# 24 matmuls of a tile of ones ahead of the first operands of a hybrid decoder layer

## The chip, the cores and the metric

The kernel runs as one program on the 8 cores of one Trainium2 chip. Each core computes 64 of the 512 output tokens. The metric is the device time of the slowest core, in microseconds; lower is better.

## What is computed

One decoder layer on x (1, 512, 2048) in float32. Two groups share one input projection: attention with forget gates (8 heads of 128) and a gated linear recurrence (RG-LRU, 1024 channels). Both are normed, gated and go through one output projection; the residual and a last RMSNorm follow.

```python
h = _rmsnorm(x, norm_g[l])
proj = jnp.einsum('bsd,dn->bsn', h, w_in[l])
q, k, v, f_logit, z_attn, x_lru, z_lru = jnp.split(proj, SPLITS, axis=-1)
log_f = jax.nn.log_sigmoid((f_logit + b_f[l]).astype(jnp.float32))
attn = _forgetting_attention(q, k, v, log_f)            # reshaped to heads
attn = _rmsnorm(attn, attn_norm_g[l]) * jax.nn.silu(z_attn)
u = _causal_depthwise_conv(x_lru, conv_w[l], conv_b[l])
lru = _rg_lru(u, w_rg[l], b_rg[l], w_ig[l], b_ig[l], lru_lambda[l])
lru = _rmsnorm(lru, lru_norm_g[l]) * jax.nn.silu(z_lru)
mixed = jnp.concatenate([attn, lru], axis=-1)
x = x + jnp.einsum('bsm,md->bsd', mixed, w_out[l])
return _rmsnorm(x, final_norm_g)
```

## The kernel before

Every core streams all weights, 80 MB, through a ring of tiles of 128 partitions by 1024 columns (512 KB each) and works on them with TensorE. The order of the tiles is one list, `UNITS` (L80 to L97); SyncE issues a load for each in that order (L352 to L372), and before each it waits until the former user of the slot is done. The first stage takes eight rounds: for s = 0 to 7 the tiles x s, XA s, Q 2s and Q 2s+1, with one small tile (own) in round 0. The ring has 8 slots in this stage, two rounds.

The recurrence's input x_lru is wanted for all 512 tokens on every core and to full precision, so x and its weights are split into a high and a low part, and each product is three matmuls (`three`, L384): high by high, high by low, low by high. A step `x_step("XA", s)` (L389) is 2 x 4 x 3 = 24 matmuls with 512 columns. ScalarE makes the high part of a tile when it has landed (`split_hi`, L663), VectorE the low part (`lo_part`, L1016: L1023 for x, L1031 for weights), and `x_step` waits for both x's and the weight's (L393, L394). The query projection is wanted for the core's own 64 tokens only; it is computed in float32 straight from the landed tile (`own_step`, L409, matmuls at L414), and its end frees the tile's slot. The loads of the next Q tiles wait for that, and the loads of x and XA behind them in SyncE's list wait with them.

After the eighth round come the sum of squares (L445), the forget gates (L452, L453, bank 7), the second half of x_lru (XB), the gates, keys, scores, values and the two output projections (L618), nearly all with TensorE at work.

At the start GpSimd makes the constants (L890 to L919). The tile `ones` (128x128 float32) is written at L895. The semaphore `zeroed` is raised by four instructions, the last of which is the iota at L899. TensorE's program begins at L436 with a wait for the low part of x 0; `x_step("XA", 0)` repeats this wait at L393. Nothing else stands in TensorE's queue ahead of it. Bank 7 of PSUM is first used at L452.

Of the kernel before, what the change touches and what calls it, by code (L numbers as in the profile page):

```python
# [28 lines left out]
P = 128  # L29
# [31 lines left out]
RAW_LAST = 8  # L61
SPLIT = 4
AHEAD = 4
OL_EARLY = 14
PROBS_AFTER = 11
OUT_BANK = {"OL": (4, 0), "OA": (3, 1)}
# [13 lines left out]
def stream():  # L80
# [7 lines left out]
    for k in range(KC):  # L88
        units += [("KT", k), ("ZA", k - 1) if k else ("ZL", KC - 1)]
    units += [("ZA", KC - 1)] + [("OL", i) for i in range(OL_EARLY)] + [("xn", 0), ("xn", 1)]  # L90
    for k in range(KC):
        units += [("V", k)] + [("xn", k + 2)] * (k + 2 < KC)
    units += [("OL", i) for i in range(OL_EARLY, 16)] + [("OA", i) for i in range(16)]
    return units
# [3 lines left out]
AT = {unit: n for n, unit in enumerate(UNITS)}  # L98
# [44 lines left out]
def hybrid_layer(nc, args):  # L143
    with ExitStack() as ctx:
# [11 lines left out]
        def own(name, shape, dt=F32):  # L156
            return sb(name, shape, region(4 * int(np.prod(shape[1:]))), dt)

        def sem(name):
            return ctx.enter_context(nc.semaphore(name))  # L160
# [73 lines left out]
        ones = own("ones", [P, P])  # L234
# [27 lines left out]
        bank = ctx.enter_context(nc.psum_tensor("bank", [P, 8, S], F32))  # L262
# [5 lines left out]
        zeroed, consts_made, masks_made = sem("zeroed"), sem("consts_made"), sem("masks_made")  # L268
# [39 lines left out]
        def lo_ready(n):  # L308

            return lo_ready_dve, LO_COUNT[n]  # L310
# [72 lines left out]
        def _(pe):  # L383
# [34 lines left out]
            def turn(src, b, done):  # L418

                for c in range(TT):  # L420
                    mm = nc.tensor.transpose(bank[:, b, c * P:(c + 1) * P], src[:, c * P:(c + 1) * P], ident[:])
                mm.then_inc(done, 1)
# [10 lines left out]
                three(bank[:, b, :], gate_hl[:, 0, c], gate_hl[:, 1, c], u_hl[:, 0, :], u_hl[:, 1, :],  # L433
                      True, True).then_inc(gates_done, 1)

            pe.wait_ge(*lo_ready(AT["x", 0]))  # L436
            for s in range(8):
                x_step("XA", s)
                if s == 0:
# [11 lines left out]
            for k in range(KC):  # L451
                nc.tensor.matmul(bank[0:2 * NH, 7, :], wf_hl[:, k, :], xT_hi[:, k, :], start=k == 0, stop=False)  # L452
                mm = nc.tensor.matmul(bank[0:2 * NH, 7, :], wf_hl[:, k, :], xT_lo[:, k, :], start=False,  # L453
                                      stop=k == KC - 1)
# [104 lines left out]
            for h in range(NH):  # L559
                for rows in ROWS:  # L560
                    mm = nc.tensor.matmul(bank[rows, 3, 0:2], sq_own[:, h, :], ones[:, 0:2], start=h == 0,
                                          stop=h == NH - 1)
# [6 lines left out]
            def turn_probs():  # L569

                pe.wait_ge(probs_ready, 1)
                pe.wait_ge(qk_split, KC)
                pe.wait_ge(L_var, 1)
                for b, quarters in ((6, (0,)), (7, (1, 3)), (3, (2,))):
                    for i in quarters:
                        for j in range(i, TT):
                            at = PT_AT[i] % 512 + (j - i) * P
                            mm = nc.tensor.transpose(bank[:, b, at:at + P],
                                                     probs[:, TRI[j] + i * P:TRI[j] + (i + 1) * P], ident[:])
                    mm.then_inc(probs_turned, 1)  # L580

            def weigh(k):

                n = AT["xn", k]
                pe.wait_ge(*lo_ready(n))
                if k == 0:
                    pe.wait_ge(pT_split, 3)
                if k >= 2:
                    pe.wait_ge(G_ready, k - 1)
                hi, lo = unit_hi_lo(n)  # L590
                dst = bank[:, 6 + k % 2, :].rearrange("p (h j r) -> p j h r", j=TT, h=NH)
                for i in range(TT):
                    c = slice(i * P, (i + 1) * P)
                    rows = slice(PT_AT[i], PT_AT[i] + (TT - i) * P)
                    p_hi, p_lo = (t[:, rows].rearrange("p (j h r) -> p j h r", h=NH, r=RUN) for t in (pT_hi, pT_lo))
                    mm = three(dst[:, i:, :, :], hi[:, c], lo[:, c], p_hi, p_lo, i == 0, i == TT - 1)
                mm.then_inc(unit_used, 1)
# [14 lines left out]
            def out_step(kind, i):  # L612

                n = AT[kind, i]
                half, k = divmod(i, NH)
                pe.wait_ge(raw_loaded[SLOT[n]], 16 * LOADS[n])
                for g, rows in enumerate(ROWS):
                    mm = nc.tensor.matmul(bank[rows, OUT_BANK[kind][half], :],  # L618
                                          (mixL if kind == "OL" else mixA)[:, k, :],
                                          raw(n)[:, g * S:(g + 1) * S], start=k == 0, stop=k == NH - 1)  # L620
                mm.then_inc(whole_used, 1)
# [8 lines left out]
            turn_probs()  # L630
            for i in range(PROBS_AFTER, OL_EARLY):
                out_step("OL", i)
# [4 lines left out]
            for k in range(KC):  # L637
                values(k)
                if k + 2 < KC:
                    weigh(k + 2)  # L640
            out_step("OL", OL_EARLY)

            pe.wait_ge(v_copied, 1)
            turn(v_out, 6, v_turned)
            out_step("OL", OL_EARLY + 1)
            pe.wait_ge(A_mixed, 1)
# [12 lines left out]
        def _(act):  # L659
# [32 lines left out]
            def early(n):  # L692

                if n == 3:
                    act.wait_ge(wf_loaded, 16)
                    activate(wf_hl[:, :, 0:NH], wf_raw[:], ACT.Copy).then_inc(wf_hi_ready, 1)
                if n == 8:
                    act.dma_start(x_own[:], args["x_own"]).then_inc(x_own_loaded, 16)
                if n == 16:
                    act.wait_ge(x_own_loaded, 16)  # L700
                    activate(x_own_sq[:], x_own[:], ACT.Square, accum_out=rstd_own[:]).then_inc(own_squared, 1)
                if n == 18:
                    act.wait_ge(own_var, 1)
                    activate(rstd_own[:], rstd_own[:], ACT.Sqrt).then_inc(own_std, 1)
# [40 lines left out]
            def z_sigmoid(done, b, dst, sig):  # L745
                act.wait_ge(done, 1)
                activate(by_rows(dst[:]), turned(b), ACT.Sigmoid).then_inc(sig, 1)
# [15 lines left out]
            def after(kind, i):  # L763
# [75 lines left out]
                if (kind, i) == ("OL", 2):  # L839

                    act.dma_start(x_res[:].rearrange("p a c -> p (a c)"), args["x_res"]).then_inc(late_loaded, 16)
                    for g, rows in enumerate(ROWS):
                        act.dma_start(gain_out[rows].rearrange("p a c -> p (a c)"),
                                      args["gain_out"][g].partition_broadcast(OWN)).then_inc(late_loaded, 16)
                if (kind, i) == ("OL", OL_EARLY - 1):
                    z_sigmoid(zA_turned, 5, zs_A, zA_sig)
# [19 lines left out]
            def square_y(half):  # L866
                act.wait_ge(out_added, half + 1)
                if half:
                    act.wait_ge(y_squared, 1)
                else:  # L870
                    act.wait_ge(A_squared, 1)
                activate(junk[:], y[:, half, :], ACT.Square, accum_out=ms_y[:, half:half + 1]).then_inc(y_squared, 1)

            for n in range(len(UNITS) + AHEAD):
                if n < len(UNITS):
                    split_hi(n)
                    early(n)
                if n >= AHEAD:
                    after(*UNITS[n - AHEAD])
            square_y(1)  # L880
# [8 lines left out]
        def _(pool):  # L889
# [76 lines left out]
            def after(kind, i):  # L966
                if (kind, i) == ("gA", 0):
                    u_lo(0)
                if (kind, i) in GATES_A:
                    t = GATES_A.index((kind, i))  # L970
                    if t < GROUP - 1:
                        u_lo(t + 1)
                    gate_input(t)
                if (kind, i) in DECAYS_A:
                    square_decay(DECAYS_A.index((kind, i)))
                if kind == "ZA" and 6 <= i < 10:
                    square_decay(i - 2)
                if (kind, i) == ("ZL", 10):
                    for t in range(GROUP):
                        drive(t)  # L980
                if (kind, i) == ("ZL", 12):
                    for t in range(GROUP):
                        mask_h(t)
                if (kind, i) == ("ZA", 1):
                    u_lo(GROUP)
                if (kind, i) in GATES_B:
                    t = GATES_B[kind, i]
                    if t + 1 < 2 * GROUP:
                        u_lo(t + 1)
                    gate_input(t)  # L990
                if (kind, i) in (("ZA", 10), ("ZA", 11)):
                    drive(2 * i - 16)
                    drive(2 * i - 15)
                if (kind, i) == ("ZA", 12):
                    for t in range(GROUP, 2 * GROUP):
                        mask_h(t)
                if kind == "OA" and i == NH + 1:

                    pool.wait_ge(late_loaded, 3 * 16)
                    pool.wait_ge(y_squared, 1)  # L1000
                    nc.gpsimd.tensor_tensor(y[:, 0, :], y[:, 0, :], gain_out[:, 0, :], ALU.mult).then_inc(y_gained, 1)  # L1001

            for n in range(AT["Q", 15] + 1, len(UNITS) + AHEAD):
                after(*UNITS[n - AHEAD])


        @block.vector
        def _(dve):
# [313 lines left out]

            for n in range(len(UNITS) + AHEAD):
                if n < len(UNITS):
# [78 lines left out]
```

## Time and profile before

| | us |
|---|---|
| median of 3 runs | 350.84 |
| the three runs | 330.6, 350.84, 350.9 |
| profiled execution, its own time | 332.6 |
| its span, slowest core (core 2) | 330.9 |
| spans of the eight cores | 327.7, 328.7, 330.9, 329.3, 329.4, 327.1, 327.7, 328.2 |
| TensorE busy with matmuls on core 2 | 306.2 (93%) |
| VectorE, ScalarE, GpSimd busy on core 2 | 161.4, 123.7, 113.7 |
| HBM traffic | 80 MB at 242 GB/s on the mean |

The profile is of one execution. Busy times of TensorE come from pipelined matmuls that overlap, so the distance from one start to the next tells more of its rate than the length of one. The column of the granted clock reads 1.00 also before the clock's first record; in that stretch the distance between matmuls is the thing to read. A wait is shown as idle time before an instruction, with what ended it.

### The profile page before, as it was taken

The page shows a single profiled execution, that of the slowest core. Times are in us where ns is not written, and L with a number is a line of the kernel's source. Part 1 is how long each engine was busy: PE and PEld are TensorE (multiplying, and loading weights), DVE is VectorE, ACT ScalarE, POOL GpSimd, SP SyncE. Part 2 cuts the span into 40 slices and gives each one's busy share as a digit, 9 for nine tenths or more (in the row PEclk, how much of TensorE's full clock was granted, in tenths as well). Part 3 has the DMA queues.
Part 4 walks back from the last instruction along what each step waited for, and adds up shares of the span by engine and source line. Part 5 has one row for each costly group of instructions (what it writes and reads, how often), then busy time and mean ns, then how long its engine had stood idle before and what let it go on. Part 6 is the DMA issues. An engine that isn't in the chain of part 4 may idle for free.

```text
span 330.9 us, 4419 instructions; the slowest of 8 cores (327.1 to 330.9 us)
## 1 busy us (share of the span) xinstructions
PE 306.2 (93%) x1758; PEld 211.3 (64%) x1758; DVE 161.4 (49%) x198; ACT 123.7 (37%) x189; POOL 113.7 (34%) x93
## 2 busy tenths in 40 slices
PE   0399989999999999999999999999999999999990
PEld 0266656664666656657768777877744888888320
DVE  0865685676946511793495213339676332210202
ACT  2242452220607339602453335351137643432001
POOL 6375597630051537892024412359100000000010
PEclk9999999999999999999999999999999999999997
DMA  5999898898646455776999657767699999999952
GB/s 157 308 338 295 265 324 205 265 299 235 182 109 192 147 169 148 198 209 200 272 301 353 241 146 212 215 208 225 175 263 304 318 323 334 316 337 317 326 188 63
DMA packets 23396, 80.10 MB, mean 242 GB/s; under 512 B 2768, under 2 KB 2896, under 8 KB 23248
## 3 DMA queue, kind: packets, MB, share of 16 engines
q1 hardware_dynamic: 22640, 77.60, 77.6%
q10 hardware_dynamic: 736, 2.22, 2.2%
q8 instruction: 14, 0.23, 0.3%
q14 instruction: 6, 0.05, 0.1%
HBM read 79.29 MB, written 0.52 MB: 241 GB/s over the span
## 4 chain that ended last, share of the span: by engine, by line
PE 80%; DMA 10%; DVE 6%; SPq 1%; ACT 1%; issue 1%; ACTq 0%
PE bank L385 14%; PE bank L414 12%; PE bank L386 12%; PE bank L387 12%; PE bank L512 8%; DMA raw_late<-in_OA 5%; PE bank L607 4%; PE bank L618 4%; PE bank L530 3%; PE bank L533 3%; PE bank L532 3%; DMA raw_ring<-in_x 3%; DMA param<-in_param 2%; DVE xT_lo L1023 1%; PE bank L452 1%; DVE u L1090 1%
## 5 line engine op out<-in xcount | busy, mean ns | idle before, releaser
L385 PE MATMUL bank<-xT_hi,w_hl_ring 128*128 128x512 f32 x128 | 52.6, 411 | 15.3 <-DVE w_hl_ring L1031 15.2
L386 PE MATMUL bank<-xT_lo,w_hl_ring 128*128 128x512 f32 x128 | 51.1, 399 | 0.0
L387 PE MATMUL bank<-xT_hi,w_hl_ring 128*128 128x512 f32 x128 | 50.9, 398 | 0.0
L385 PEld LDWEIGHTS bank<-xT_hi,w_hl_ring 128*128 128x128 f32 x128 | 24.7, 193 | 29.3 <-DVE w_hl_ring L1031 18.6
L414 PE MATMUL bank<-raw_ring,own_g 128*64 128x512 f32 x168 | 42.0, 608 | 0.0
L939 POOL TENSOR_TENSOR u_hl<-u,u_hl 128x512 fp32r<-128x512 f32 x8 | 14.3, 1787 | 70.4 <-ACT u_hl L661 70.4
L1031 DVE TENSOR_TENSOR w_hl_ring<-raw_ring,w_hl_ring 128x1024 fp32r<-128x1024 f32 x16 | 27.2, 1701 | 17.8 <-ACT w_hl_ring L661 17.7
L1023 DVE SCALAR_TENSOR_TENSOR xT_lo<-raw_ring,param,xT_hi 128x512 fp32r<-128x512 f32 x16 | 22.9, 1468 | 18.6 <-ACT xT_hi L661 18.6
L1166 DVE TENSOR_TENSOR qk_lo<-bank,qk_hi 128x512 fp32r<-128x512 f32 x16 | 11.0, 688 | 39.2 <-ACT qk_hi L661 39.2
L1001 POOL TENSOR_TENSOR y<-y,gain_out 128x512 f32<-128x512 f32 x1 | 1.3, 1275 | 83.8 <-ACT junk L661 83.8
L387 PEld LDWEIGHTS bank<-xT_hi,w_hl_ring 128*128 128x128 f32 x128 | 24.6, 192 | 5.6
L386 PEld LDWEIGHTS bank<-xT_lo,w_hl_ring 128*128 128x128 f32 x128 | 24.8, 194 | 4.9
L661 ACT ACTIVATE xT_hi<-raw_ring,param 128x512 fp32r<-128x512 f32 x16 | 10.7, 715 | 38.4 <-DMA raw_ring<-in_x 34.1
L661 ACT ACTIVATE qk_hi<-bank 128x512 fp32r<-128x512 f32 x16 | 9.6, 597 | 41.0 <-PE bank L533 37.1
L933 POOL TENSOR_TENSOR sq<-raw_ring 128x512 f32<-128x512 f32 x15 | 18.3, 1217 | 19.1 <-DMA raw_ring<-in_x 17.8
L512 PEld LDWEIGHTS bank<-q_all,raw_ring 128*128 128x128 f32 x176 | 20.7, 192 | 5.9 <-issue 5.7
L935 POOL TENSOR_TENSOR sq_sum<-sq_sum,sq 128x512 f32<-128x512 f32 x15 | 22.5, 1501 | 1.2
L512 PE MATMUL bank<-q_all,raw_ring 128*128 128x64 f32 x176 | 21.6, 276 | 0.0
L385 PE MATMUL bank<-pT_hi,xn_hl_ring 128*128 128x512 f32 (+1 forms) x64 | 21.4, 334 | 0.0
L530 PE MATMUL bank<-xT_hi,qk_hi 128*128 128x512 f32 (+1 forms) x64 | 21.1, 329 | 0.0
L387 PE MATMUL bank<-pT_hi,xn_hl_ring 128*128 128x512 f32 (+1 forms) x64 | 20.7, 323 | 0.0
L386 PE MATMUL bank<-pT_lo,xn_hl_ring 128*128 128x512 f32 (+1 forms) x64 | 20.6, 321 | 0.0
(193 smaller groups left out, 552.1 us busy)
## 6 DMA issues: line engine op xcount, KB each, us to landing
raw_ring<-in_Q SPq DMA_DIRECT2D x16, 512.0 KB, 6.8
raw_ring<-in_ZL SPq DMA_DIRECT2D x16, 512.0 KB, 6.5
raw_ring<-in_KT SPq DMA_DIRECT2D x11, 512.0 KB, 6.1
raw_ring<-in_ZA SPq DMA_DIRECT2D x10, 512.0 KB, 5.6
raw_ring<-in_x SPq DMA_DIRECT2D x8, 512.0 KB, 8.2
raw_ring<-in_XA SPq DMA_DIRECT2D x8, 512.0 KB, 8.8
raw_ring<-in_XB SPq DMA_DIRECT2D x8, 512.0 KB, 4.3
raw_ring<-in_OL SPq DMA_DIRECT2D x8, 512.0 KB, 5.0
```

Source lines behind the costliest of these rows:

```text
L385: nc.tensor.matmul(dst, a_hi, b_hi, start=start, stop=False)
L386: nc.tensor.matmul(dst, a_hi, b_lo, start=False, stop=False)
L387: return nc.tensor.matmul(dst, a_lo, b_hi, start=False, stop=stop)
L414: mm = nc.tensor.matmul(bank[rows, b, :], own_g[:, k, :], raw(n)[:, g * S:(g + 1) * S], start=k == 0, stop=k == KC - 1)
L512: mm = nc.tensor.matmul(dst[:, :, h, :], w[:, h * P:(h + 1) * P], q, start=True, stop=True)
L530: nc.tensor.matmul(dst, q1, xT_hi[:, k, 0:n], start=k == 0 and j > 0, stop=False, skip_group_check=True)
L661: return nc.scalar.activation(dst, src, f, **kw)
L933: nc.gpsimd.tensor_tensor(sq[:], src, src, ALU.mult).then_inc(sq_made, 1)
L935: nc.gpsimd.tensor_tensor(sq_sum[:], sq_sum[:], sq[:], ALU.add).then_inc(sq_added, 1)
L939: nc.gpsimd.tensor_tensor(u_hl[:, 1, :], u[:, t % GROUP, :], u_hl[:, 0, :].bitcast(F32), ALU.subtract).then_inc(u_split, 1)
L1023: ins = nc.vector.scalar_tensor_tensor(out=xT_lo[:, k, :], in0=src[:, kk * S:(kk + 1) * S], scalar=col(V_G, k), in1=xT_hi[:, k, :].bitcast ...
L1031: ins = nc.vector.tensor_tensor(lo[:, 0:cols], src[:, 0:cols], hi[:, 0:cols].bitcast(F32), ALU.subtract)
```

## The change

TensorE's first wait is no longer for the first operands but for the constants. Then it multiplies the tile of ones by itself 24 times into the first 128 columns of bank 7, each time overwriting it. Nobody reads the result. The first step follows, with its own waits for its operands.

```diff
+WARM = 24
 ...
-            pe.wait_ge(*lo_ready(AT["x", 0]))
+            pe.wait_ge(zeroed, 4)
+            for _ in range(WARM):
+                nc.tensor.matmul(bank[:, 7, 0:P], ones[:], ones[:], start=True, stop=True)
             for s in range(8):
                 x_step("XA", s)
```

## Rows read from the trace of the kernel before

**Rows 1.** Waits of TensorE, core 2: us in total, times, longest us.
```profile
PE bank L385 <- DVE w_hl_ring L1031: 15.2, 2, 13.8
...
PE bank L618 <- DMA raw_late<-in_OA: 0.3, 2, 0.2
```

**Rows 2.** Busy time by stretch, core 2: stretch, length, engines, clock, DMA share, GB/s.
```profile
62.50:310.00 247.50, 246.31 (x1518) 176.27 (x1516) 120.05 (x162) 101.35 (x156) 71.70 (x44) 1.00 0.80 240
280.00:320.00 40.00, 39.92 (x308) 26.81 (x306) 6.22 (x11) 10.20 (x19) 1.27 (x1) 1.00 0.97 317
```

**Rows 3.** Timeline of TensorE, core 2: start us, us, instruction, idle time before it.
```profile
13.81 0.77 PE L385 MATMUL bank<-xT_hi,w_hl_ring 128*128 128x512 f32 x1 [13.81 <-DVE w_hl_ring L1031]
...
19.06 0.61 PE L385 MATMUL bank<-xT_hi,w_hl_ring 128*128 128x512 f32 x1
19.49 0.41 PE L386 MATMUL bank<-xT_lo,w_hl_ring 128*128 128x512 f32 x1
...
22.13 1.94 PE L414 MATMUL bank<-raw_ring,own_g 128*64 128x512 f32 x8
24.00 0.50 PE L385 MATMUL bank<-xT_hi,w_hl_ring 128*128 128x512 f32 x1
...
29.70 1.94 PE L414 MATMUL bank<-raw_ring,own_g 128*64 128x512 f32 x8
...
39.25 0.47 PE L385 MATMUL bank<-xT_hi,w_hl_ring 128*128 128x512 f32 x1
```

**Rows 4.** Timeline of TensorE, core 0, from its first matmul.
```profile
11.95 0.77 PE L385 MATMUL bank<-xT_hi,w_hl_ring 128*128 128x512 f32 x1 [11.95 <-DVE w_hl_ring L1031]
...
14.65 0.52 PE L385 MATMUL bank<-xT_hi,w_hl_ring 128*128 128x512 f32 x1
...
18.97 1.94 PE L414 MATMUL bank<-raw_ring,own_g 128*64 128x512 f32 x8
22.01 0.47 PE L385 MATMUL bank<-xT_hi,w_hl_ring 128*128 128x512 f32 x1 [1.10 <-DVE w_hl_ring L1031]
```

**Rows 5.** Timeline of VectorE, core 2: the low parts of XA 1 and XA 3.
```profile
21.19 2.31 DVE L1031 TENSOR_TENSOR w_hl_ring<-raw_ring,w_hl_ring 128x1024 fp32r<-128x1024 f32 x1
...
36.81 2.29 DVE L1031 TENSOR_TENSOR w_hl_ring<-raw_ring,w_hl_ring 128x1024 fp32r<-128x1024 f32 x1
```

**Rows 6.** Timeline of GpSimd, core 2, start of the kernel.
```profile
1.73 0.19 POOL L895 MEMSET ones<- 128x128 f32 x1
...
2.22 0.71 POOL L899 IOTA token_group<- 128x512 f32 x1
```

**Rows 7.** TensorE, core 2: a float32 matmul in the timeline, transposes in the chain.
```profile
76.55 1.02 PE L445 MATMUL bank<-sq_sum,ones 128*128 128x512 f32 x2
...
251.80 1.25 PE bank L578 x10
```

**Rows 8.** End of the kernel, cores 2 and 0: last dense matmuls, clock by stretch.
```profile
321.57 1.08 PE L618 MATMUL bank<-raw_late,mixA 128*64 128x512 f32 x4 [0.17 <-DMA raw_late<-in_OA]
...
326.00:327.00 1.00, 0.00 (x0) 0.00 (x0) 0.25 (x1) 0.21 (x1) 0.00 (x0) 0.86 0.00 0
...
316.69 2.75 PE L618 MATMUL bank<-raw_late,mixA 128*64 128x512 f32 x12
...
322.00:323.00 1.00, 0.00 (x0) 0.00 (x0) 0.89 (x2) 0.77 (x2) 0.00 (x0) 0.55 0.00 0
```

**Rows 9.** Timeline of SyncE and ScalarE, core 2: loads of round 3, its x taken.
```profile
23.25 1.19 SPq L372 DMA_DIRECT2D raw_ring<-in_Q  x2
24.54 0.76 SPq L372 DMA_DIRECT2D raw_ring<-in_x  x1
...
32.44 1.34 ACT L661 ACTIVATE xT_hi<-raw_ring,param 128x512 fp32r<-128x512 f32 x2 [4.05 <-DMA raw_ring<-in_x]
```

**Rows 10.** The same x tile on core 0: issued by SyncE, taken by ScalarE.
```profile
21.38 0.55 SPq L372 DMA_DIRECT2D raw_ring<-in_x  x1
...
31.76 1.34 ACT L661 ACTIVATE xT_hi<-raw_ring,param 128x512 fp32r<-128x512 f32 x2 [3.57 <-DMA raw_ring<-in_x]
```

## The prediction

> **What bounds the kernel now.** I first read the waits of TensorE on the slowest core, core 2 [rows 1]. All its idle time behind the vector engine is 15.2 us in two waits: 13.8 us before the first matmul and the other 1.4 us later. The reader is to see how little idle time comes after the first operands. The stretches say the same [rows 2]: from 62.5 to 310 us TensorE is busy 246.31 of 247.50 us, so whatever lead it has at 62.5 us is carried far. Near the end a second resource is full: from 280 to 320 us the DMA share is 0.97, and TensorE waits 0.3 us for the last weights [rows 1].
>
> Then the timeline of the first steps [rows 3]. Step XA 0 is 24 matmuls of 512 columns. On core 2 they start at 13.81 and the next work, the Q step, at 22.13: 8.32 us. The same 24 matmuls of XA 1 go from 24.00 to 29.70: 5.70 us. The difference, 2.62 us, is the clock: matmuls follow each other by 0.43 us (19.06 to 19.49), which is 512 columns at 1.2 GHz, until 19.49; then at about 0.23 us, 2.4 GHz. So the rise came 5.7 us after the first matmul. Core 0 [rows 4] rises near 14.9 us, 3.0 us after its first at 11.95, and loses less: 18.97 minus 11.95 is 7.02 us, 1.3 us over the 5.70.
>
> The third thing to see is what holds the steps after that. Core 0, which finished XA 0 early, then stood idle 1.10 us before XA 1, waiting for the vector engine's low part of the weights. On core 2 that low part is ready at 21.19 + 2.31 = 23.50 us, only 0.50 us before XA 1 starts, and the one for XA 3 at 36.81 + 2.29 = 39.10 us, where TensorE starts at 39.25 [rows 3, 5]. That is contact: XA 3 starts 0.15 us after its data, with no idle time listed. TensorE and its data run side by side in this stage.
>
> **The change part by part.** (1) TensorE's first wait on the operands is replaced by a wait on `zeroed`. Step XA 0 repeats the removed wait itself (L393), so order and correctness of the real work stand. `zeroed` reaches 4 when the last iota ends, 2.22 + 0.71 = 2.93 us; `ones` was written at 1.73 [rows 6]. Nothing else is queued on TensorE ahead of the operands, so this wait costs nothing.
>
> (2) 24 calls are added. A call with f32 operands becomes two matmul instructions: the one call at L445 shows as x2 [rows 7]. So there are 48 instructions with 128 columns each. No row has this form as a multiplication; the nearest are the ten transposes of L578, equally 128*128 on 128x128 f32, which take 1.25 us on the chain [rows 7], 0.125 us each. 48 x 0.125 = 6.0 us at the high clock. At the low one I double it (0.43 against 0.23): 12.0 us. For the other end I take the instructions of L445, four times as wide: 1.02 us for two, 0.5 us each, used in a rival below. With the work starting at 3.0 us and the clock rising 3.0 to 5.7 us later, as on cores 0 and 2, the end is 3.0 + rise + (12.0 - rise)/2, so 10.5 to 11.9 us. Core 2's operands come at 13.81: the cover is the idle time of [rows 1], and it suffices. Nobody waits for bank 7 then; its next use is L452, which starts its own accumulation.
>
> (3) What they are to remove is the low-clock loss in XA 0: 2.6 us on core 2, 1.3 on core 0. That needs the clock to hold over the gap from the last added matmul to the operands, on core 2 from 11.9 or 10.5 to 13.8: 1.9 to 3.3 us. The only falls in this trace are at the end [rows 8]. Core 2's dense matmuls end at 321.57 + 1.08 = 322.65, with two very small ones at L655 later; its clock reads 0.86 in 326 to 327, so it fell at 326.7, 4.1 us after. Core 0's dense matmuls end at 316.69 + 2.75 = 319.44 and its clock reads 0.55 in 322 to 323: it fell at 322.1, 2.7 us after. The gap lies across these two, so holding is a little better than even.
>
> The Trainium skill, "TensorE: Matmul & The Clock Gate", section "HAM oscillation — how this bites in real kernels", says that a long enough idle gap between bursts throws the clock back to the low level, so that the next burst pays the ramp again. The rows of the end agree that it falls after 2.7 and 4.1 us without dense work. By that rule taken against this change the saving of XA 0 would be lost, and the time would be that of before; this is rival A.
>
> (4) If it holds, where does 2.6 us go on core 2? XA 0 and the first Q step end 2.6 us earlier. XA 1 can't start before 23.50 + 0.15 = 23.65: it moves 0.35 us, and TensorE idles the other 2.3. The Q step's early end does free slots: SyncE issues the next Q, x and XA loads behind it, at 23.25 and after [rows 9]. They would go 2.6 us earlier. What that brings shows between cores: core 2 issues this x load at 24.54 and ScalarE takes it at 32.44; core 0 issues it at 21.38 and ScalarE takes it at 31.76 [rows 9, 10]. Issued 3.16 us sooner, there 0.68 us sooner: a ratio of 0.22, since loads queue up behind each other. 2.6 x 0.22 = 0.56 us earlier data for XA 3, enough for the 0.35 us by which TensorE comes sooner. The next contact is the 1.4 us wait. Its loads are freed by the Q step at 29.70, which moves by 0.35, so its data move by 0.35 x 0.22 = 0.08 up to 0.35 us. I take 0.3, near the upper end, since TensorE itself is 0.35 ahead and other cores' loads move too, partly against it by crowding. Behind 62.5 us nothing is added or taken [rows 2], except that the full DMA of the last stage may swallow some of it.
>
> The sum: 330.9 - 0.3 = 330.6 us of span. Around the span lay 332.6 - 330.9 = 1.7 us in the profiled execution, so 332.3 like for like. Of the three runs shown one took 330.6 us, and two 350.84 and 350.9, 18 us above the profiled execution, for which its profile has no row. The profiled one stands with the first. I take the middle of 330.6 and 332.6, 331.6, less 0.3: **331.3 us**.
>
> **The rivals.**
>
> A, the clock falls again. For it: the gap of 1.9 to 3.3 us against falls after 2.7 and 4.1; against it, a gap shorter than either if the clock rises late. The real matmuls then pay 1.3 to 2.6 us again, the same as now. Time 331.6, no change.
>
> B, the whole loss of XA 0 comes back at the end. It needs data that are ready 2.6 us sooner at every contact. For it: XA 0 is on core 2's chain and later stages are dense. Against it: contact at XA 1, at XA 3 and the 1.4 us wait. 331.6 - 2.6 = 329.0, 0.8% faster, still within 2%.
>
> C, the change doesn't do what it says: ones times ones leave the clock low. Then the 48 take 12.0 us, end at 15.0, and core 2's operands wait 15.0 - 13.81 = 1.2 us with XA 0 slow as before. 332.8. For it: no row shows the clock under such operands. Against it: the rise on all real work within 3.0 to 5.7 us.
>
> D, slower: each added instruction costs more than its transposes, since the weight load isn't hidden behind so short a matmul. Cover ends at (13.81 - 2.93)/48 = 0.227 us each; from there every 0.1 us each adds 4.8 us at the front. With the 0.5 us of L445, which is four times as wide, it would be 24 us, ending at 27, 13 us late: 344.8, 4% slower. It costs over 2% (6.6 us) from 0.36 us each. Against it: ten transposes with ten weight loads of the same shape at 0.125, which leaves room for 80% more.
>
> **How the numbers follow.** Forecast 0.45; A 0.38; B 0.07; C 0.06; D 0.02; some other small effect 0.02. Among executions like the profiled one the likeliest case's own range is 329.0 to 333.0: from B's 329.0 to the profiled 332.6 or C's 332.8. B counted from the lower run would be 330.6 - 2.6 = 328.0; the low end of the whole range, 328.5, lies between the two. The range for the time as such reaches from there up to the other two runs of the same kernel, 350.9, because no step of mine moves a run from the one to the other: 328.5 to 351.5, with 0.6 us above 350.9 for what C adds. About 2% is what a measurement of this kernel can tell from no change. All but D end within it: faster 0.03, same 0.94, slower 0.03.
>
> **What would show it.** Right: 48 matmuls from ones between 3.0 and 10.5 to 11.9 us, their spacing halving on the way; XA 0 at 0.23 us a matmul on the cores where the clock held and 5.7 us long; then 1 to 2.5 us idle before XA 1 for the vector engine's low part, at a start near 23.6 on a core like core 2; the same 246.3 us busy from 62.5 to 310. Wrong: no new idle time before XA 1 and a lead of 2 us or more at XA 7 (B); matmuls 0.43 us apart in XA 0 (A); the last matmul from ones after the low part is ready (C, D). A slowest core whose loads come late for other reasons can hide 0.3 us altogether.

## The result, and the profile after

The changed kernel is slightly slower: ratio to the kernel before 1.0049, 95% interval 1.0029 to 1.0069 (median of 14 runs 332.69 us against 330.94). The time lies in the stated range, the direction was forecast wrongly: 0.3 us less was expected, about 1.6 us more was measured. That is far inside the 2% that the chances spoke of, but clear of no change by the interval. In some executions of either kernel one or both dies ran at a lower granted clock and the time was 341 us or more here; the ratios leave them out, and where a set below had hardly any others, its numbers are those of the dies that kept the clock, called undisturbed.

The profiled execution took 331.25 us, its slowest core (again core 2) 329.5 us. That is less than the 330.9 us before, and 331.25 lies beside the forecast 331.3 by luck: which of many executions is profiled matters more here than the change, so the trace shows the mechanism and the ratio the size. Waits of TensorE on core 2 (us in total, times, longest), against [rows 1]:

```profile
PE bank L386 <- DVE w_hl_ring L1034: 4.5, 2, 2.3
PE bank L439 <- POOL token_group L902: 3.0, 1, 3.0
```

Of the 13.8 us ahead of the first matmul 3.0 are left, for the constants. Of the 4.5 us in two waits 2.24 are the rest of the wait for the first operands; the other 2.27 stand before XA 3, where TensorE did not wait, while the 1.4 us before XA 4 are gone. The timeline of TensorE on core 2, against [rows 3] (L386 to L388 are the former L385 to L387, L415 the former L414):

```profile
2.99 7.02 PE L439 MATMUL bank<-ones 128*128 128x128 f32 x48 [2.99 <-POOL token_group L902]
12.25 0.47 PE L386 MATMUL bank<-xT_hi,w_hl_ring 128*128 128x512 f32 x1 [2.24 <-DVE w_hl_ring L1034]
...
13.22 0.63 PE L386 MATMUL bank<-xT_hi,w_hl_ring 128*128 128x512 f32 x1
13.64 0.63 PE L387 MATMUL bank<-xT_lo,w_hl_ring 128*128 128x512 f32 x1
...
16.20 0.40 PE L387 MATMUL bank<-xT_lo,w_hl_ring 128*128 128x512 f32 x1
16.44 0.40 PE L388 MATMUL bank<-xT_hi,w_hl_ring 128*128 128x512 f32 x1
...
19.48 1.94 PE L415 MATMUL bank<-raw_ring,own_g 128*64 128x512 f32 x8
21.35 0.50 PE L386 MATMUL bank<-xT_hi,w_hl_ring 128*128 128x512 f32 x1
...
34.63 1.94 PE L415 MATMUL bank<-raw_ring,own_g 128*64 128x512 f32 x8
38.84 0.47 PE L386 MATMUL bank<-xT_hi,w_hl_ring 128*128 128x512 f32 x1 [2.27 <-DVE w_hl_ring L1034]
...
40.47 0.63 PE L386 MATMUL bank<-xT_hi,w_hl_ring 128*128 128x512 f32 x1
40.90 0.63 PE L387 MATMUL bank<-xT_lo,w_hl_ring 128*128 128x512 f32 x1
...
46.11 1.94 PE L415 MATMUL bank<-raw_ring,own_g 128*64 128x512 f32 x8
```

Four things are to be seen. The 48 matmuls of ones take 7.02 us and end at 10.0, so 2.24 us are idle before XA 0. XA 0 starts at the high clock, but the clock falls at once: from 13.22 the matmuls are 0.43 us apart, until 16.20. XA 0 takes 7.23 us instead of 8.32. TensorE is then ahead by 2.65 us (21.35 against 24.00 for XA 1); 1.09 of it is the shorter XA 0, the other 1.56 are operands that came earlier in this execution (12.25 against 13.81). It arrives at XA 3 with 2.27 us to wait, where it had none listed. And in XA 3 the clock falls a second time: from 38.84 to the Q step at 46.11 is 7.27 us for the 24 matmuls that take 5.70 at the high clock, so the fall costs 1.6 us. XA 3 itself starts 0.41 us earlier than before (38.84 against 39.25), and its Q step starts later than before (46.11 against 44.90). The stretches of core 2 show the granted clock around it and the dense rest, against [rows 2]:

```profile
36.00:40.00 4.00, 1.73 (x9) 1.01 (x6) 3.20 (x4) 2.11 (x5) 3.28 (x3) 1.00 0.87 242
40.00:43.50 3.50, 3.50 (x11) 2.72 (x10) 3.50 (x3) 0.64 (x3) 3.28 (x3) 0.51 0.87 341
43.50:46.00 2.50, 2.50 (x12) 1.86 (x10) 1.87 (x5) 2.28 (x3) 2.36 (x2) 1.00 0.10 41
62.50:310.00 247.50, 246.31 (x1518) 176.25 (x1516) 119.53 (x162) 101.37 (x156) 70.76 (x44) 1.00 0.79 243
```

From 62.5 to 310 us TensorE is busy 246.31 us, to the hundredth as before: what the change does, it does in the first stage. The shorter span of this core is another matter. XA 6 starts at 63.13 us against 63.36, which is 0.2 of the 1.4 us. Most of the rest lies in the last 12 matmuls. Before, they were held up by the last weights and took 3.56 us, from 319.09 to 322.65 [rows 1, 8]; here they take 2.75 us. The first of them before, and all of them here:

```profile
319.09 1.08 PE L618 MATMUL bank<-raw_late,mixA 128*64 128x512 f32 x4
```
```profile
318.57 2.75 PE L621 MATMUL bank<-raw_late,mixA 128*64 128x512 f32 x12
```

The loads of round 3 on core 2, against [rows 9]:

```profile
21.89 0.62 SPq L373 DMA_DIRECT2D raw_ring<-in_x  x1
...
32.04 1.34 ACT L664 ACTIVATE xT_hi<-raw_ring,param 128x512 fp32r<-128x512 f32 x2 [5.14 <-DMA raw_ring<-in_x]
```

Issued 2.65 us sooner, taken 0.40 us sooner. Over all cores not even that is left. XA 3 started at 38.6, 39.6, 39.3, 37.8, 39.8, 38.0, 37.7 and 38.7 us on cores 0 to 7 before, and at 38.4, 38.9, 38.8, 39.3, 39.4, 37.8, 38.3 and 38.8 after: the mean is 38.7 both times. The other executions that were profiled say more. SyncE issued this x tile at 22.9 us on the mean of the eight cores before (23.1 in a4_before_fill below, the same kernel up to this point), and ScalarE took it at 31.9 (31.7). In the four full profiles of the changed kernel (this one, a1_same, b1_same2, e1_same5) it was issued at 21.6, 21.6, 21.4 and 21.3 and taken at 31.9, 32.6, 32.7 and 32.3; XA 3 started at 38.7, 39.4, 39.5 and 39.4. Issued about 1.5 us sooner, it came no sooner, and in three of the four later.

Core 0 shows the other place. Its matmuls of ones ended at 10.98 us and XA 0 began at 11.02, so that there was no gap, and XA 0 took 5.6 us; it then stood idle for 2.89 us (1.10 in [rows 4]) and did the first third of XA 1 at the low clock:

```profile
16.66 1.94 PE L415 MATMUL bank<-raw_ring,own_g 128*64 128x512 f32 x8
21.49 0.63 PE L386 MATMUL bank<-xT_hi,w_hl_ring 128*128 128x512 f32 x1 [2.89 <-DVE w_hl_ring L1034]
```

### The profile page after: what moved, and what is told of

The parts are those of the page before. It is cut to its first block, busy times and chain, and to the rows that moved or that the text cites. A ratio compares the mean times of both kernels' runs of the same rounds, so it can differ in the third digit from the quotient of the medians.

```text
span 329.5 us, 4515 instructions; the slowest of 8 cores (326.8 to 329.5 us)
## 1 busy us (share of the span) xinstructions
PE 313.0 (95%) x1806; PEld 218.7 (66%) x1806; DVE 159.1 (48%) x198; ACT 124.0 (38%) x189; POOL 113.3 (34%) x93
## 4 chain that ended last, share of the span: by engine, by line
PE 86%; DVE 6%; DMA 5%; ACT 1%; issue 1%; SPq 0%; ACTq 0%
PE bank L386 14%; PE bank L388 12%; PE bank L415 12%; PE bank L387 12%; PE bank L621 9%; PE bank L515 8%; PE bank L610 5%; DMA raw_ring<-in_x 3%; PE bank L533 3%; PE bank L536 3%; PE bank L535 3%; DMA param<-in_param 2%; DVE xT_lo L1026 1%; PE bank L455 1%; DVE u L1093 1%; PE bank L456 1%
## 5 line engine op out<-in xcount | busy, mean ns | idle before, releaser
L386 PE MATMUL bank<-xT_hi,w_hl_ring 128*128 128x512 f32 x128 | 52.8, 412 | 4.5 <-DVE w_hl_ring L1034 4.5
L388 PE MATMUL bank<-xT_hi,w_hl_ring 128*128 128x512 f32 x128 | 51.3, 401 | 0.0
L387 PE MATMUL bank<-xT_lo,w_hl_ring 128*128 128x512 f32 x128 | 51.2, 400 | 0.0
L415 PE MATMUL bank<-raw_ring,own_g 128*64 128x512 f32 x168 | 42.0, 608 | 0.0
L386 PEld LDWEIGHTS bank<-xT_hi,w_hl_ring 128*128 128x128 f32 x128 | 24.9, 194 | 18.8 <-DVE w_hl_ring L1034 8.8
L1026 DVE SCALAR_TENSOR_TENSOR xT_lo<-raw_ring,param,xT_hi 128x512 fp32r<-128x512 f32 x16 | 21.5, 1385 | 20.5 <-ACT xT_hi L664 20.5
L388 PEld LDWEIGHTS bank<-xT_hi,w_hl_ring 128*128 128x128 f32 x128 | 24.6, 192 | 5.6
L387 PEld LDWEIGHTS bank<-xT_lo,w_hl_ring 128*128 128x128 f32 x128 | 24.9, 195 | 5.0
L515 PE MATMUL bank<-q_all,raw_ring 128*128 128x64 f32 x176 | 21.6, 276 | 0.0
L664 ACT ACTIVATE w_hl_ring<-raw_ring 128x1024 fp32r<-128x1024 f32 x16 | 16.9, 1054 | 12.1 <-DMA raw_ring<-in_XB 6.2
L386 PE MATMUL bank<-pT_hi,xn_hl_ring 128*128 128x512 f32 (+1 forms) x64 | 21.3, 334 | 0.0
L664 ACT ACTIVATE G<-bank,param 128x512 f32<-128x512 f32 x16 | 11.0, 687 | 27.3 <-PE bank L388 27.3
```

Of the source, the lines that this page charges most:

```text
L386: nc.tensor.matmul(dst, a_hi, b_hi, start=start, stop=False)
L387: nc.tensor.matmul(dst, a_hi, b_lo, start=False, stop=False)
L388: return nc.tensor.matmul(dst, a_lo, b_hi, start=False, stop=stop)
L415: mm = nc.tensor.matmul(bank[rows, b, :], own_g[:, k, :], raw(n)[:, g * S:(g + 1) * S], start=k == 0, stop=k == KC - 1)
L515: mm = nc.tensor.matmul(dst[:, :, h, :], w[:, h * P:(h + 1) * P], q, start=True, stop=True)
L664: return nc.scalar.activation(dst, src, f, **kw)
```

## The experiments

Every set was compared with the kernel before on its own chip. "Low cores" below are cores whose mean granted clock over an execution lies under 0.9865. With one fall, at the end, as before, nearly all cores have 0.987 to 0.996; a fall of the size seen above takes about 0.005 off. The line is rough: in the first profile six cores had a fall ahead of the end and two of them lie under the line, since one such fall left 0.986 to 0.989.

**The changed kernel again, three times.** No edit.

> The changed kernel once more, beside the others and with a profile of its own. Theory 1 (the lead of TensorE turns into waits for data before XA 1 and XA 3, and in these waits the clock falls to 1.2 GHz again): ratio 1.003 to 1.007; the slowest core is one whose clock fell twice or more, once of it after 20 us, each fall costing about 1.7 us. Theory 2 (the loads of all cores come earlier, crowd each other and land later): same ratio, but the slowest core has its extra time as waits for data, at an unchanged number of falls. Theory 3 (only the gap between the matmuls of ones and the first operands matters): same ratio, extra time before 20 us.

> The changed kernel a third time, as the measure for the three beside it. Theory 1 (TensorE's lead becomes idle time before XA 1, XA 3 or XA 6, the clock falls there, and the slowest core is one on which that happened late): ratio 1.001 to 1.006, 15 to 25 of 100 cores with a mean clock below 0.9865 (two falls or more ahead of the last), and most slowest cores among them. If the first comparison's 1.005 was that set's luck: 0.999 to 1.001.

> The changed kernel beside the two below, on another chip than the last two sets, whose die 0 ran at a lower clock throughout. 1.001 to 1.005.

Measured: 1.0009 (0.9988 to 1.0030), 1.0026 (1.0008 to 1.0044), 1.0047 (1.0023 to 1.0070). With the first comparison's 1.0049 the four lie between 0.1 and 0.5%, three of them clear of 1. Mean span of all cores over the three sets: 328.6, 328.4, 328.5 us before and 329.0, 328.9, 329.1 changed, 0.5 us more. Mean of the slowest core: 330.3, 329.8, 329.9 before and 330.9, 330.7, 331.2 changed, 0.9 us more. Of 224 core spans 59 (26%) were low cores, with a mean of 329.6 us; in 16 of the 28 executions the slowest core was one of them. Of the before kernel's 680 core spans one was. Changed cores above 0.9915 had a mean of 328.8, against 328.4 for the like of before.

In the profile of b1_same2 the slowest core is again one with a fall in XA 3, behind a wait of 2.10 us; its timeline and stretches:

```profile
36.92 1.94 PE L415 MATMUL bank<-raw_ring,own_g 128*64 128x512 f32 x8
40.96 0.47 PE L386 MATMUL bank<-xT_hi,w_hl_ring 128*128 128x512 f32 x1 [2.10 <-DVE w_hl_ring L1034]
...
48.20 1.94 PE L415 MATMUL bank<-raw_ring,own_g 128*64 128x512 f32 x8
```
```profile
core 2: 331.7 us, clock 0.984
...
38.00:41.40 3.40, 1.30 (x7) 0.43 (x3) 2.87 (x3) 1.83 (x4) 2.81 (x3) 1.00 0.89 245
41.50:44.80 3.30, 3.30 (x9) 2.62 (x8) 3.24 (x3) 1.11 (x3) 3.08 (x3) 0.50 0.95 315
```

In a1_same it is core 1 (332.5 us), whose clock fell at 65.5 us behind a wait of 2.1 us before XA 6. Among the 40 cores of this kernel profiled on undisturbed dies sixteen had a fall behind XA 0, most of them in XA 1. Four had one later than 35 us, and each of the four was the slowest of its execution (or die). The profile of before has no fall at all between the first rise and 322 us.

**More matmuls of ones, so that there is no gap.**

```diff
-WARM = 24
+WARM = 40
```

> 40 matmuls of ones instead of 24. 24 took 7.0 us with about 0.43 us a call at the low clock and 0.21 at the high one, so 40 end at about 13.0 to 14.1 us, where the first operands come (11.2 to 14.3): the gap is closed and the clock should hold through XA 0 on nearly all cores. Theory 3: everything lost comes back, ratio 0.994 to 1.000. Theory 1: XA 0 takes 5.7 us on all cores, but TensorE then waits 1 to 2.5 us before XA 1 and again before XA 3, and the clock falls there: ratio 1.002 to 1.007, no better than the changed kernel. Theory 2: as theory 1 in time, with no falls.

Measured: 1.0009 (0.9996 to 1.0021). The matmuls of ones end at about 13.5 to 14.9 us, on some cores up to 3.5 us after the first operands, and XA 0 runs high on every core. Core 0 (the first four lines) and core 1 (the last) in the timeline of TensorE:

```profile
2.99 10.81 PE L439 MATMUL bank<-ones 128*128 128x128 f32 x80 [2.99 <-POOL token_group L902]
...
19.20 1.94 PE L415 MATMUL bank<-raw_ring,own_g 128*64 128x512 f32 x8
24.00 0.77 PE L386 MATMUL bank<-xT_hi,w_hl_ring 128*128 128x512 f32 x1 [2.86 <-DVE w_hl_ring L1034]
...
30.99 1.51 PE L415 MATMUL bank<-raw_ring,own_g 128*64 128x512 f32 x6
...
38.71 0.47 PE L386 MATMUL bank<-xT_hi,w_hl_ring 128*128 128x512 f32 x1 [1.47 <-DVE w_hl_ring L1034]
```

This settles the main point. The low-clock time of XA 0 is wholly removed and nothing comes back. XA 1 starts 0.15 us after its data on seven of eight cores and XA 3 on seven too; before, XA 1 did so on four. Cores above 0.9915 (60 of 96) have a mean span of 328.56 us, the like cores of before on this chip 328.57. So a fully removed loss is worth nothing: the data of XA 1 and XA 3 set when these steps start, as they set the start of XA 3 on seven of eight cores before. Core 0 above pays a fall behind its 2.86 us wait: 7.0 us for XA 1. The five low cores have a mean of 330.5. Theory 3, that only the first gap matters, has fallen.

**Fill the wait before XA 3**, in the changed kernel and in the one before (six matmuls of ones between the Q steps of round 2 and XA 3):

```diff
             for s in range(8):
+                if s == 3:
+                    for _ in range(FILL):      # FILL = 6
+                        nc.tensor.matmul(bank[:, 7, 0:P], ones[:], ones[:], start=True, stop=True)
                 x_step("XA", s)
```

> The changed kernel with 6 more matmuls of ones (1.3 us at the high clock) between the Q steps of round 2 and XA 3, where its profile shows TensorE idle 0.95 to 2.3 us on seven of eight cores. Theory 1: the wait is filled with work, the fall near 40 us is gone, the ratio goes down to 0.999 to 1.002. Theory 2 and 3: the ratio stays at 1.004 to 1.006.

> The kernel before, without the early matmuls of ones, with 6 of them (1.3 us) before XA 3, where it starts 0.15 us after its data. It gives the price of 1.3 us of TensorE time at this place. If TensorE is what bounds the stage: ratio 1.003 to 1.004. If the data of XA 4 to XA 6 hold it anyway (theories 1 and 2): 1.000 to 1.002. Theory 3 says nothing of it.

Measured: a3_fill 1.0008 (0.9991 to 1.0025), beside 1.0009 for the changed kernel in this set: inconclusive, since there was hardly an excess to take away. Its low cores were 23%; in its profile no clock fell behind the filled wait, and the four falls ahead of the end all lie at XA 0. a4_before_fill tells more: 1.0007 (0.9993 to 1.0022), that is 0.2 us of 330 for 1.3 us of added TensorE work at the place where core 2 meets its data. Timeline of TensorE, core 2:

```profile
37.53 1.94 PE L415 MATMUL bank<-raw_ring,own_g 128*64 128x512 f32 x8
39.40 1.60 PE L441 MATMUL bank<-ones 128*128 128x128 f32 x12
40.76 0.47 PE L386 MATMUL bank<-xT_hi,w_hl_ring 128*128 128x512 f32 x1
```

and its waits, where [rows 1] had 1.4 us behind the first:

```profile
PE bank L386 <- DVE w_hl_ring L1035: 14.1, 2, 14.0
```

XA 3 starts at 40.76, 1.5 us later than in [rows 3], and the end hardly moves: of the waits behind XA 0 this core has 0.1 us left. A delay is absorbed as a lead is. Data set the pace of this stage in both directions.

**Hold the clock through both waits** (WARM = 40, and 6 more before XA 1 and before XA 3).

```diff
+FILL = {1: 6, 3: 6}
 ...
+                if s in FILL:
+                    for _ in range(FILL[s]):
+                        nc.tensor.matmul(bank[:, 7, 0:P], ones[:], ones[:], start=True, stop=True)
                 x_step("XA", s)
```

> 40 matmuls of ones at the start, 6 more before XA 1 and 6 more before XA 3 (1.3 us each): the clock is kept at 2.4 GHz from 6 to 9 us on. Theory 1a (the falls are all that is wrong): nearly no core below a clock of 0.9915, ratio 0.993 to 0.997, the low-clock time of XA 0 (1.5 to 2.9 us) comes back at the end. Theory 1b (the falls are only a symptom of waiting; the arrival of data sets the pace up to XA 7, whatever the clock): no falls either, but ratio 0.999 to 1.002.

Measured: 1.0049 (1.0027 to 1.0072), where the changed kernel had 1.0026. The clock held: one low core of 80, and in the profile no fall before the end on any core. Both forms of theory 1 (only the falls cost, or only the data hold the stage) had expected less. Waits of TensorE on its slowest core:

```profile
PE bank L387 <- DVE w_hl_ring L1038: 2.6, 3, 1.5
```

Adding 12 calls where the waits were from 0 to 2.9 us long puts work on cores that had nothing to wait for, so part of this is the filler's own price. It still shows that a clock without falls doesn't make this kernel faster than before.

**A later, shorter start** (8 calls once XA 0's weights have landed).

```diff
+            pe.wait_ge(raw_loaded[SLOT[AT["XA", 0]]], 16)
             for _ in range(WARM):                  # WARM = 8
```

> 8 matmuls of ones, begun only when the weights XA 0 have landed (7.8 to 10.1 us in the profile of before), 3.4 us at the low clock, so that they end 0.2 to 0.7 us before the first operands with no gap to fall in. Theory 1: TensorE still gets 1 to 1.7 us ahead and waits at XA 1 and XA 3: ratio 0.999 to 1.003, some cores below 0.9865, fewer than with 24. Theory 3 (only the first gap harms): 0.995 to 0.998.

Measured: 1.0001 (0.9985 to 1.0016), 15% low cores. It neither costs nor brings anything.

**Move 1 MB of loads out of the contested rounds** (the load of x_own and its squares three rounds later, WARM = 40), and the same without matmuls of ones.

```diff
-                if n == 8:
+                if n == 20:
                     act.dma_start(x_own[:], args["x_own"]).then_inc(x_own_loaded, 16)
 ...
```

> 40 matmuls of ones, and the 1 MB load of x_own (issued at 18 us, landed at 27 us, in the middle of the loads for rounds 2 and 3) issued three rounds later, its squares with it. If the loads of rounds 1 to 3 are what TensorE's lead runs into (theory 1b), taking 1 MB away from them brings XA 3 forward by up to 1 MB / 330 GB/s = 3 us: ratio 0.992 to 0.998, with the waits moved to rounds 5 and 6 where x_own now lands. If it only moves the same wait: 0.999 to 1.002.

> The kernel before with only the load of x_own three rounds later, without matmuls of ones. Beside the 1.015 with 40 matmuls of ones it tells whose cost that was. If it was the place of the load: 1.008 to 1.015, with waits of 2 us or more before XA 5. If it was the two together (TensorE ahead, then stopped): 1.000 to 1.004.

Measured: b4_xown_warm40 1.0151 (1.0107 to 1.0196). XA 3 came forward by 0.5 us on the mean (38.2), but the wait moved, mostly to XA 5, and grew; its slowest core's waits and stretches:

```profile
PE bank L386 <- DVE w_hl_ring L1034: 5.1, 2, 4.4
```
```profile
53.00:56.00 3.00, 0.03 (x2) 0.00 (x0) 3.00 (x3) 0.33 (x1) 2.78 (x3) 1.00 0.95 325
56.20:62.90 6.70, 5.50 (x13) 4.37 (x14) 5.55 (x5) 4.28 (x5) 5.77 (x4) 0.50 0.95 311
```

After a wait of 4.4 us the clock stayed low for 6.8 us. c2_before_xown has no ratio. On the undisturbed die the mean slowest core was 330.7 us (5 executions) against 329.0 (3) for the kernel before, 1.7 us more; counted by die in the same way b4_xown_warm40 has 3.5 us more (333.1 against 329.6). So about half of the cost is the place of the load, as far as two chips can be compared; that lies between the two cases that I had set out.

This run shows one thing more. It has no matmuls of ones, and its slowest undisturbed core, core 5, has a fall in XA 6 behind a long wait all the same:

```profile
64.74 0.47 PE L385 MATMUL bank<-xT_hi,w_hl_ring 128*128 128x512 f32 x1 [2.88 <-DVE w_hl_ring L1031]
```
```profile
66.00:69.40 3.40, 3.40 (x10) 2.62 (x9) 3.40 (x3) 0.54 (x2) 3.18 (x3) 0.50 0.88 270
```

Matmuls of ones are not needed for such a fall; a wait of 2.88 us behind work at the high clock was enough.

**No lead at all** (12 calls).

```diff
-WARM = 24
+WARM = 12
```

> 12 matmuls of ones: they end near 7 us, at least 4 us before the first operands, so the clock is at or back at 1.2 GHz when XA 0 starts, and TensorE gets no lead. If the lead and the waits and falls behind it cost the time: ratio 0.999 to 1.001, no core below 0.9865. If the matmuls of ones themselves disturb (their reads, their power): half of the changed kernel's excess or more, 1.001 to 1.003.

> 12 matmuls of ones, which end at about 8 us; the clock falls before the operands come and XA 0 starts low, so TensorE has next to no lead over the kernel before. If the lead with its waits and falls is what costs: 0.999 to 1.001. If the early matmuls themselves cost (power, reads of SBUF, loads held up): 1.001 to 1.003.

> 12 matmuls of ones, no lead for TensorE. On the undisturbed die of the last two sets its slowest core took 328.6 us where the kernel before took 328.7 to 329.0 and the changed kernel 330.1 to 330.4. If that is the lead: 0.999 to 1.001.

Measured: e2_warm12 0.9993 (0.9976 to 1.0009), beside 1.0047 for the changed kernel: the two intervals don't meet. On the undisturbed dies of the two other sets the slowest core took 328.6 and 328.6 us, against 329.0 and 328.7 before and 330.4 and 330.1 changed. Nearly all its cores are low ones, because the clock rises on the 12 calls and falls again while TensorE is idle ahead of XA 0, which then starts low as it did before. Timeline and stretches, core 2:

```profile
2.99 4.81 PE L439 MATMUL bank<-ones 128*128 128x128 f32 x24 [2.99 <-POOL token_group L902]
13.59 0.77 PE L386 MATMUL bank<-xT_hi,w_hl_ring 128*128 128x512 f32 x1 [5.79 <-DVE w_hl_ring L1034]
14.15 0.63 PE L387 MATMUL bank<-xT_lo,w_hl_ring 128*128 128x512 f32 x1
```
```profile
10.40:17.10 6.70, 3.51 (x8) 2.81 (x9) 4.38 (x6) 1.28 (x4) 1.34 (x2) 0.50 0.99 317
```

Matmuls of ones as such do no harm. The harm comes with the 24, and so with the lead and what it changes behind them. Here the x tile of round 3 was taken at 32.0 us on the mean and XA 3 started at 38.8, as before. This is the clearest result of the study.

**Fill only in VectorE's shadow.** c3_hidden has WARM = 40 and calls before and after x's low part; d1_shadow and e3_shadow have WARM = 24 and only the calls after it:

```diff
+HID = {1: 3, 3: 4}
 ...
                     pe.wait_ge(*lo_ready(AT["x", s]))
+                if kind == "XA" and s in HID:
+                    for _ in range(HID[s]):
+                        nc.tensor.matmul(bank[:, 7, 0:P], ones[:], ones[:], start=True, stop=True)
                 pe.wait_ge(*lo_ready(n))
```

> The changed kernel once more, the measure for the three beside it: 1.001 to 1.005 (so far 1.0049, 1.0009 and 1.0026), with 15 to 35 of 100 cores below a mean clock of 0.9865, where the kernel before has none.

> 40 matmuls of ones at the start, and matmuls of ones in the shadow of TensorE's own waits: before XA 1 four when x 1 has landed and four when x 1's low part is ready, while VectorE still needs 1.2 to 2.3 us for the weights; before XA 3 two and two. They keep the clock up and delay TensorE by at most a few tenths. If the falls cost the excess: few cores below 0.9865, ratio 0.998 to 1.001, under the changed kernel beside it by 0.001 to 0.004. If it is not the falls but what TensorE's lead does to the loads: 1.002 to 1.005.

> The changed kernel, the measure for the two beside it: 1.001 to 1.005, with 15 to 40 of 100 cores below a mean clock of 0.9865.

> The changed kernel with 3 matmuls of ones before XA 1 and 4 before XA 3, each begun when x's low part is ready and so in the shadow of the 1.2 to 2.3 us that VectorE still needs for the weights: they break up the wait and should delay no step. If the falls in these waits carry the excess: half as many cores below 0.9865 or fewer, and the ratio 0.001 to 0.003 under the changed kernel's beside it. If TensorE's lead costs through the loads: the same ratio as the changed kernel's.

> Waits before XA 1 and XA 3 partly filled in VectorE's shadow. On the undisturbed die of the last set 4 of 100 cores lay below 0.9865 against 23 for the changed kernel, and the slowest core took 329.6 us against 330.1. If the falls carry a good part of the excess: 0.001 to 0.002 under the changed kernel's ratio. If they don't: the same ratio within 0.001.

Measured on the undisturbed dies, mean slowest core: changed kernel 330.4 us (9 executions), c3_hidden 329.7 (6), before 329.0 (3); in the other set changed 330.1 (10), d1_shadow 329.6 (7), before 328.7 (4). Low cores fell from 42% to 0 and from 23 to 4%. e3_shadow, with a ratio: 1.0024 (1.0009 to 1.0038) beside 1.0047 (1.0023 to 1.0070), with 14% low cores beside 28%. In all three sets the filled versions give back 0.5 to 0.7 us of the slowest core's time, a third to a half of its excess of 1.3 to 1.4, but the intervals overlap. In c3_hidden the 40 early calls are a second difference, which may have a share in its 0.7. On its undisturbed die, with no fall before the end in the profile, it is still 0.7 us above the kernel before. So the falls seem to carry a part and not all; the size of the part is not shown.

## Why the prediction was wrong, point by point

**The bound.** Right: dense from 62.5 us on, contact with the data before that. a2_warm40 and a4_before_fill show it from both sides.

**The cost of the added matmuls.** Forecast slightly too long: 48 instructions of 0.107 us at the high clock, 0.213 at the low one, not 0.125 and 0.25. They end at 10.0 to 11.1 us, not 10.5 to 11.9. Gaps were up to 3.5 us, so the clock was less likely to hold than I said: on five of eight cores it fell at 12.8 to 14.5 us. Core 2 still saved 1.1 us in XA 0 (7.23 against 8.32). The idle time that I had named as a sign, 1 to 2.5 us before XA 1 on a core like core 2, did not come there: its data were ready at 21.19 us and it started at 21.35. Cores 0, 5 and 6, which ran XA 0 at the high clock, had it with 2.89, 2.69 and 1.85 us.

**The step that failed.** It is step 4, in both of its terms. I wrote that TensorE "idles the other 2.3" us before XA 1, and priced that idle time at nothing. It was the same kind of gap whose fall I had just worked out from [rows 8]. The clock fell behind such waits, of 2.89 us before XA 1 on core 0 and of 2.27 us before XA 3 on core 2. A fall costs 1.6 us of TensorE's time. One in XA 1 can still be absorbed: core 0 had 0.13 us left to wait before XA 3. On the four cores with a fall in XA 3 or later no wait for data followed that could have shrunk, so it was not made up.

I had weighed the rule of the Trainium skill, "TensorE: Matmul & The Clock Gate", "HAM oscillation", only at the gap before XA 0, as a rival (A) whose price was nothing gained. The traces agree with the rule at that gap (2.24 us on core 2) and at these later waits.

**What the lead brings.** This is the other term of step 4, the 0.3 us taken off. I took a ratio of 0.22 from two cores of one execution, 0.56 us earlier data for XA 3. Core 2 showed 0.40, the mean of eight cores zero, and three other profiles had the tile 0.4 to 0.9 us later than before though it was issued 1.3 to 1.6 us sooner. Core 0's loads may have come early because its whole stream had started early (its XA 0 began at 11.95 us, core 2's at 13.81); that is argued. With the DMA share mostly at 0.9 or more in these rounds, an earlier issue only waited longer.

**The sum.** In the profiled cores (40 changed, 8 before) first operands, later idle time and half the low-clock time in the steps add up to the span less 312 us within a few tenths on nearly every core. Before: 12.9 + 1.7 + 2.1 = 16.7 us. Changed: 12.6 + 3.0 + 1.6 = 17.2. The clock gave 0.6 us and earlier operands 0.2, the waits took 1.2. Of the 1.6 us that the low clock still takes only 0.8 lie in XA 0, so the added matmuls did save 1.3 us there; the other 0.7 are the falls in later steps, where the kernel before has none. Only eight cores stand on one side, but 0.5 us is also what the spans of all executions say. The slowest of eight cores suffers more, since one unlucky core is enough.

**Rivals.** A came nearest in what the clock did, not in time. B (all comes back) fell with a2_warm40. C and D did not occur: the clock rose 3.0 to 5.2 us after the first of the ones in this profile, and no operand waited for them. There was no rival for falls behind later waits, nor for loads that come later when they are issued earlier; those were the missing ones. The change stayed inside 2%, as the chances had it.

**Open.** How the excess divides, and why cores with a high mean clock are still some 0.3 us above before. That the loads of eight cores, released earlier and together, crowd each other (theory 2) would fit the later x tile and the later start of XA 3 in three of the four profiles, and also that both are as before with 12 calls. But in b3_late8 the tile was issued as early (21.3 us) and taken at 31.9, as before, and no run took the crowding apart from the falls, so it isn't shown. No version tried beats the kernel before; the best, 12 calls, equals it.

## What to carry to other kernels

An engine that was made faster ahead of a data-bound stage gained nothing here but idle time; find the next place where it stands 0.15 us behind its data before counting the gain. Idle time of 2 to 3 us on TensorE was not free even where it was hidden, because the work behind it could run at half the clock. With eight cores, price a change by what it does to the unluckiest core: take spans and clocks of many executions, not the one profile.

## What the runs showed of the hardware

- Clocks fell behind waits of 1.9 us (core 3 in a1_same, before XA 1), 2.1 and 2.3 us inside the stage, shorter than the two times that I read from the end of the kernel (2.7 us, 4.1 us). Longer waits passed without a fall (2.81 us on core 4 in a1_same before XA 1), and so did both that the kernel before has near 2 us (core 3, 1.90 us before XA 1 and 2.25 us before XA 6). So the length of a wait alone does not tell whether the clock falls.
- Matmuls of 128 columns of ones raise the clock as real operands do, in all profiles with 12 or more calls at the start 2.8 to 6.2 us after the first of them, and a float32 call of this form takes two instructions of 0.107 us at the high clock.
- A low-clock stretch cost half its length in the step that it hit: 1.6 us for the 3.4 us seen in XA 3.
- An earlier issue did not bring a load sooner where the DMA share was mostly 0.9 or more (median 0.98 over all cores of the four profiles from 21 to 33 us): the x tile of round 3, issued 1.3 to 1.6 us sooner on the mean of eight cores, was taken 0.1 to 0.9 us later.
